# Reordering the tail of a mixer's input projection: value product by unit, sigmoid stores one tile later, value copies on VectorE

## The edit

Four things in this stage. The value product is computed unit by unit: all four token blocks with the first unit, then all four with the second, and the semaphore that releases the copies is raised once, after the last product. The copies of v from PSUM are made by VectorE in place of ScalarE, all four behind that one wait. ScalarE stores the decay sigmoids behind the fourth and fifth q/k copy in place of the third and fourth, and the rate sigmoids behind the sixth and seventh in place of the fifth and sixth. ScalarE computes the inverse norms of the keys after the split of the last unit, in place of ahead of the last q/k copy, and VectorE multiplies them in after its split of the last unit, in place of before; two of its four running sums come after the split of unit 10.

```diff
--- before.py
+++ after.py
@@ -351,15 +351,12 @@
         self.step(dve, dve.scalar_tensor_tensor(out=cum3, in0=ends, scalar=-0.5, in1=cum3, op0=ALU.mult, op1=ALU.add))
         self.step(dve, dve.tensor_tensor(sig3, cum3, sig3, ALU.subtract))
 
-    def unit_keys(self, dve):
-        kkn = self.H["kkn"]
+    def keys(self, dve):
+        kkn, rate = self.H["kkn"], self.H["rate"]
         dve.wait_ge(self.rstd, 1)
         for f in range(FT):
             self.step(dve, dve.scalar_tensor_tensor(out=kkn[:, f, :], in0=self.k[:, f, :], scalar=par_col(self.const, PARAM_AT["rw_k_k"] + f),
                                                     in1=kkn[:, f, :], op0=ALU.mult, op1=ALU.mult))
-
-    def keys(self, dve):
-        kkn, rate = self.H["kkn"], self.H["rate"]
         dve.wait_ge(self.stored, 2 * FT)
         for f in range(FT):
             x = self.tmp[:, f % 2, :]
@@ -427,35 +424,36 @@
                     if k + 2 < KC:
                         feats.turn(pe, k + 2)
                 n = 2
-                for i in range(1, FU):
+                for i in range(1, NU):
                     wts.wait(pe, i)
-                    for half in range(2):
-                        if n >= NBANK:
-                            done = n - NBANK + 1
-                            pe.wait_ge(mixed, min(done, RT))
-                            if done > RT:
-                                pe.wait_ge(qk_st, done - RT)
-                        split_product(pe, banks[n % NBANK][:, :], lambda k: wts.parts(i, k, slice(half * P, (half + 1) * P)),
-                                      lambda k: [x[:, k, :] for x in xnT], KC).then_inc(ready, 1)
-                        n += 1
-                        turn = (n - RT - 1) // 2
-                        for f in ((n - RT - 1) % 2 * 2, (n - RT - 1) % 2 * 2 + 1):
-                            if n > RT and turn == 0:
-                                early.sums(pe, f)
-                            elif n > RT and turn == 1:
-                                early.decay(pe, f)
-                            elif n > RT and turn == 2:
-                                early.rates(pe, f)
-                wts.wait(pe, FU)
-                pe.wait_ge(qk_st, 2 * FT)
-                for c, part in ((0, 0), (1, 0), (0, 1), (1, 1), (2, 0), (2, 1), (3, 0), (3, 1)):
-                    if (c, part) == (0, 1):
-                        wts.wait(pe, FU + 1)
-                    m = split_product(pe, vbank[c][:, part * UNIT:(part + 1) * UNIT],
-                                      lambda k: [x[:, k, c * P:(c + 1) * P] for x in xnT],
-                                      lambda k: wts.parts(FU + part, k, slice(0, UNIT)), KC)
-                    if part:
-                        m.then_inc(v_ready, 1)
+                    if i < FU:
+                        for half in range(2):
+                            if n >= NBANK:
+                                done = n - NBANK + 1
+                                pe.wait_ge(mixed, min(done, RT))
+                                if done > RT:
+                                    pe.wait_ge(qk_st, done - RT)
+                            split_product(pe, banks[n % NBANK][:, :], lambda k: wts.parts(i, k, slice(half * P, (half + 1) * P)),
+                                          lambda k: [x[:, k, :] for x in xnT], KC).then_inc(ready, 1)
+                            n += 1
+                            turn = (n - RT - 1) // 2
+                            for f in ((n - RT - 1) % 2 * 2, (n - RT - 1) % 2 * 2 + 1):
+                                if n > RT and turn == 0:
+                                    early.sums(pe, f)
+                                elif n > RT and turn == 1:
+                                    early.decay(pe, f)
+                                elif n > RT and turn == 2:
+                                    early.rates(pe, f)
+                    else:
+                        part = i - FU
+                        if part == 0:
+                            pe.wait_ge(qk_st, 2 * FT)
+                        for c in range(TT):
+                            m = split_product(pe, vbank[c][:, part * UNIT:(part + 1) * UNIT],
+                                              lambda k: [x[:, k, c * P:(c + 1) * P] for x in xnT],
+                                              lambda k: wts.parts(i, k, slice(0, UNIT)), KC)
+                            if c == TT - 1 and part == 1:
+                                m.then_inc(v_ready, 1)
 
             @block.gpsimd
             def _(pool):
@@ -502,19 +500,17 @@
                     act.wait_ge(ready, n + 1)
                     act.activation(qk[:, j, :], banks[n % NBANK][:, :], ACT.Copy,
                                    scale=HD ** -0.5 if j < FT else 1.0).then_inc(qk_st, 1)
-                    for f in (2 * (j % 2), 2 * (j % 2) + 1):
+                    pair = (0, 1) if j % 2 else (2, 3)
+                    for f in pair:
                         if j == 0:
-                            early.squares(act, f + 2)
-                        elif j in (2, 3):
+                            early.squares(act, f)
+                        elif j in (3, 4):
                             early.store_decay(act, f)
-                        elif j in (4, 5):
+                        elif j in (5, 6):
                             early.store_rate(act, f)
-                    if j == 6:
-                        early.inverse_norms(act)
-                wts.split_high(act, FU + 1)
-                for c in range(TT):
-                    act.wait_ge(v_ready, c + 1)
-                    act.activation(v[:, c, :], vbank[c][:, :], ACT.Copy).then_inc(v_st, 1)
+                for j in range(FU + 1, NU):
+                    wts.split_high(act, j)
+                early.inverse_norms(act)
 
             @block.vector
             def _(dve):
@@ -545,14 +541,18 @@
                 early.bound(dve, 2)
                 early.bound(dve, 3)
                 wts.split_low(dve, 9)
-                for f in range(FT):
-                    early.scan(dve, f)
+                early.scan(dve, 0)
+                early.scan(dve, 1)
                 wts.split_low(dve, 10)
+                early.scan(dve, 2)
+                early.scan(dve, 3)
                 early.centre(dve)
                 wts.split_low(dve, 11)
-                early.unit_keys(dve)
                 wts.split_low(dve, 12)
                 early.keys(dve)
+                dve.wait_ge(v_ready, 1)
+                for c in range(TT):
+                    dve.tensor_copy(v[:, c, :], vbank[c][:, :]).then_inc(v_st, 1)
 
 
 def split_product(pe, out, a, b, n):
```

## The program it belongs to

```python
u = rmsnorm(h, norm_mix_g) @ w_in              # (512, 1024) @ (1024, 3328)
q, k, v = split(u[..., :1536])                 # stick-breaking attention
# the other 1792 columns feed the RWKV-7 group, after the token shift:
um = uf + (token_shift(uf) - uf) * shift_mu    # r, k, v, xw, xa, xg
w_log = -softplus(-(w0 + tanh(xw) @ w2)) - 0.5
decay = exp(-exp(w_log))
a = sigmoid(a0 + xa @ a2)
kk = hs(k * k_k)
kk = kk * rsqrt(maximum(sum(kk * kk, -1), 1e-24))
k = k * (1.0 + (a - 1.0) * k_a)
```

## The kernel as it stood

| | before |
|---|---|
| time, median of 3 | 1440.73 us |
| time of the profiled execution | 1440.73 us |
| its span | 1439.0 us |
| TensorE matmul busy | 1280.1 us (89%) |
| VectorE busy | 568.4 us (40%) |
| ScalarE busy | 479.1 us (33%) |
| GpSimd busy | 139.4 us (10%) |
| mean granted TensorE clock | 0.946 of full speed |

### Its profile

How to read it: one execution, slowest core, us unless ns; L and a number is a source line. 1 busy time by engine, 2 the same in 40 slices (tenths; PEclk the granted TensorE clock), 3 DMA queues, 4 the chain that set the end, 5 groups by cost and what they waited for, 6 DMA issues and landing times. The chain is left out here.

```text
span 1439.0 us, 24362 instructions
## 1 busy us (share of the span) xinstructions
PE 1280.1 (89%) x10299; PEld 992.4 (69%) x10299; DVE 568.4 (40%) x1026; ACT 479.1 (33%) x808; POOL 139.4 (10%) x202
## 2 busy tenths in 40 slices
PE   5999979799969589987881999999989979899988
PEld 5886845599848455544441998888867868666668
DVE  3335422655462323321225323444448754522232
ACT  4333366602243301110114234555545534111130
POOL 4000023000000022322210001222100000000000
PEclk9999999999979789998895999999999989999999
DMA  4422000000148579999975545223161035113021
GB/s 147 124 88 88 1 1 0 9 4 4 61 139 320 193 254 389 386 384 394 404 296 185 139 139 103 89 89 91 55 88 59 31 142 184 57 59 117 0 68 50
DMA packets 92488, 195.53 MB, mean 136 GB/s; under 512 B 9510, under 2 KB 73084, under 8 KB 79452
## 3 DMA queue, kind: packets, MB, share of 16 engines
q1 hardware_dynamic: 86604, 183.48, 37.4%
q0 software_dynamic: 5200, 8.40, 1.8%
q10 hardware_dynamic: 576, 2.10, 0.4%
HBM read 184.74 MB, written 16.81 MB: 140 GB/s over the span
## 5 line engine op out<-in xcount | busy, mean ns | idle before, releaser
L1784 PE MATMUL hidden_ps<-w_gate,gathered_t 128*64 128x256 f32 x432 | 116.3, 430 | 24.4 <-DMA w_up<-exp_w_up_dram 24.4
L1784 PE MATMUL hidden_ps<-w_up,gathered_t 128*64 128x256 f32 x432 | 116.3, 430 | 0.0
L1784 PEld LDWEIGHTS hidden_ps<-w_gate,gathered_t 128*64 128x64 f32 x432 | 64.7, 155 | 62.8 <-issue 34.1
L613 DVE TENSOR_TENSOR w_in_low<-w_in_raw,w_in_high 128x2048 fp32r<-128x2048 f32 x20 | 45.8, 2292 | 116.8 <-ACT w_in_high L605 116.8
L565 PE MATMUL proj_ps<-block_in_high,w_in_low 128*128 128x512 f32 x232 | 90.5, 390 | 0.0
L565 PE MATMUL proj_ps<-block_in_low,w_in_high 128*128 128x512 f32 x232 | 90.5, 390 | 0.0
L565 PE MATMUL proj_ps<-block_in_high,w_in_high 128*128 128x512 f32 x232 | 90.4, 390 | 0.0
L1347 PE MATMUL wo_ps<-w_out_high,wo_x_high 128*128 128x256 f32 x256 | 75.2, 294 | 16.6 <-DVE w_out_low L613 16.6
L565 PE MATMUL gate_ps<-block_in_high,gate_w_high 128*128 128x512 f32 x192 | 79.6, 415 | 11.1 <-DVE gate_w_low L613 11.1
L565 PE MATMUL gate_ps<-block_in_low,gate_w_high 128*128 128x512 f32 x192 | 76.6, 399 | 0.0
L565 PE MATMUL gate_ps<-block_in_high,gate_w_low 128*128 128x512 f32 x192 | 76.4, 398 | 0.0
(11 more groups left out here) (457 smaller groups left out, 3102.7 us busy)
## 6 DMA issues: line engine op xcount, KB each, us to landing
w_gate<-exp_w_gate_dram SPq DMA_DIRECT2D x27, 1024.0 KB
w_up<-exp_w_up_dram SPq DMA_DIRECT2D x27, 1024.0 KB
w_down<-exp_w_down_dram SPq DMA_DIRECT2D x27, 1024.0 KB
w_in_raw<-w_in_dram SPq DMA_DIRECT2D x20, 1024.0 KB, 5.6
slot_scratch_and_keys<-w_in_dram SPq DMA_DIRECT2D x14, 1024.0 KB, 5.4
vb<-w_in_dram SPq DMA_DIRECT2D x6, 1024.0 KB, 5.6
gate_w_raw_odd<-w_in_dram SPq DMA_DIRECT2D x6, 1024.0 KB, 5.8
slot_scratch_and_keys<-exp_w_gate_dram SPq DMA_DIRECT2D x5, 1024.0 KB
```

Source lines behind the costliest of these rows:

```text
L613: dve.tensor_tensor(self.part[1][n % 2], self.slot(n), self.part[0][n % 2], ALU.subtract).then_inc(self.low, 1)
L1784: x = pe.matmul(g_bank[e % 2][a * CAP:(a + 1) * CAP, 0:DE], xT[e % 2][:, k, :], w[:, k, :], start=(k == 0), stop=(k == KC - 1))
```

## On the chip

New time over old: 1.0086, so slower.

The kernel after took 1450.98 us (median of 5 runs, 1449.13 to 1451.39), before 1440.73 us beside it; the ratio is 1.0086, with a 95% interval from 1.0067 to 1.0104. That is 10.25 us between the medians, and 12.4 us by the ratio, which goes over more executions, where 6.3 us were forecast. The profiled execution took 1456.26 us (span 1454.4 us). It is one of the longer ones: over all 30 executions, the kernel after took from 1448.87 to 1459.13 us, with a median of 1451.93 us.

What follows compares the result with a forecast made beforehand. The prediction took TensorE to bound the mixer's input projection. It added 4.5 us of waits and 2.1 us of end copies, less 0.3 us: 6.3 us on 1440.73 us, so 1447.0 us, range 1443.5 to 1449.5.

Steps and rivals of the forecast that it cites:

- Three waits of about 1.5 us, 4.5 us in all: At the fourth to sixth q/k tile, TensorE waits for the copy and one sigmoid store: about 1.5 us each, 4.5 us.
- The last q/k copy 0.3 us earlier: At the last q/k tile, ScalarE's copy no longer queues behind the inverse norms' exponential, saving about 0.3 us.
- The key features stay hidden: At the value product, later inverse norms cost nothing: key features end some 19 us after the last q/k copy, product about 23.
- 2.1 us for four copies behind the last product: At the stage's end, four VectorE copies of 0.69 us each replace one ScalarE copy of 0.60 us: 2.1 us more.
- No later work is resized, so the shift carries to the end: Behind the input projection, later stages keep their durations, so the 6.3 us shift reaches the kernel's end unchanged.
- a higher clock behind the shifted idle times: In later stages, shifted idle times raise the granted clock, giving 1441.5 us; chance of within 0.2% 0.09, faster 0.03.
- waits behind the stage would absorb the shift: In later stages, waits on weight transfers absorb the shift, giving 1441.5 us; chance of within 0.2% 0.09, faster 0.03.

## Afterwards

### Why the prediction was wrong

The forecast was 1447.0 us, slower by 6.3 us; measured were 1450.98 us. The direction and every place of cost within the stage were right; the largest of them was put at half of what it is, and one step, that nothing behind the stage would change, was wrong.

The main cause of the outcome is that the sigmoid stores come one q/k tile later. TensorE may not overwrite a feature bank before its sigmoid is stored, and the stores now stand behind the q/k copy of the very tile after which TensorE wants the bank. Moved late alone, with nothing else of the change, they made the kernel slower by a ratio of 1.0051 (1.0024 to 1.0078), 6.2 us; the change without them was slower by 1.0031 (1.0007 to 1.0054), 3.6 us. Together that is 1.0082, and the whole change measured 1.0086. The intervals are wide, and about 1.15 us of the first is a wait that the whole change doesn't have: with only the stores moved, the inverse norms of the keys still stand ahead of the last q/k copy.

- *Three waits of about 1.5 us, 4.5 us in all.* This is the term that was mis-sized. By a turn is meant the time from one q/k copy to the next, where TensorE takes two small products behind a tile. The waits are there, three times 1.26 us of shown idle time, and with TensorE kept busy in them by full-size products the three turns take 26.80 us for 22.72 before, so the waits by themselves cost 4.08 us. But the change made the turns take 31.50 us, 8.78 more. The other 4.70 us, for which the forecast had no term, is the granted clock, which fell from 1.00 to 0.50 behind each wait and stayed there for some 3.5 us, so that products of the next tile took 0.63 us in place of 0.39. Filling the waits kept the clock at 1.00 with the waits as long as in the kernel after. So the price of the wait is its length and also what the clock does behind it. The Trainium skill, TensorE: Matmul & The Clock Gate, section "A second HAM failure mode: psum-queue depth-cycling", tells of this kind: short idle times between groups of matmuls while banks are cycled, with the clock going up and down and throughput lost between bursts. This trace agrees, with 1.57 us lost behind a wait for 1.36 us waited. The profile of before already had a hint: from 184 to 200 us, behind short work and waits of several us, its granted clock was 0.79.
- *The last q/k copy 0.3 us earlier.* Right: 5.44 us behind the one before it, for 5.77.
- *The key features stay hidden.* Right: VectorE ended them at 184.6 us and was idle for 5.73 us before the value copies.
- *2.1 us for four copies behind the last product.* Right: 2.00 us more from the last q/k copy to the first score.
- *No later work is resized, so the shift carries to the end.* Wrong. In the profile of the kernel after, the stretch from the first score to the output projection takes 239.3 us for 236.0 before, at the same instructions. TensorE is idle for 2.91 us in place of 0.94 at the join, and the granted clock is 0.68 in the 3 us behind it. With the copies released bank by bank, the idle time at the join is 1.05 us, the stretch takes 236.0 us again, and the kernel measured 1.0044 in place of 1.0086. What is lost is the clock: over the stretch TensorE is busy for 204.5 us in place of 200.7, with the same number of products. The four copies and the idle time at the join don't bring that by themselves. In one profile of a kernel that had both (the small products of the turns moved into the middle of the next tile), TensorE was idle for 2.92 us at the join, the clock stayed at 1.00 behind it, and the stretch took 236.3 us. With the join filled by nine full-size products the first scores ran at full clock, 1.0 us sooner, but the clock then fell at a later wait, and the stretch stayed at 239.4 us. So the cause of the 3.3 us is the granted clock; why it falls at one wait or at another isn't settled.
- *The strongest way to the other side, a higher clock behind the shifted idle times.* The clock was the thing to watch, but in the other direction. The other way, that waits behind the stage would absorb the shift, isn't seen: in the profiles the output projection began 13.4 us later than before, and the end came 15.4 us later.

What stays open: why the clock falls behind one wait and not behind another. With the stores late and nothing else changed, two of the three waits of 1.26 us had the fall and the third did not, and a wait of 2.24 us ahead of the value product, with products on all 128 rows right behind it, had none. The Trainium skill, TensorE: Matmul & The Clock Gate, section "What's actually happening", states that the chip's look at the array's activity runs freely and isn't aligned to the kernel, so that the same kernel shows the change at different points. The traces fit that so far: a wait of 2.25 us for GpSimd in the attention left the clock at 1.00 in the kernel before, and a wait of 2.26 us at the same place was followed by a fall with the join filled. Whether full-size products right behind the wait keep the clock up isn't settled either. With the small products moved into the middle of the next tile, they did at all three waits in the profiled execution, but the nine others of that kernel took 3 to 11 us longer, at a mean granted clock of 0.941 to 0.946 for 0.952, and have no profile.

### What to carry to other kernels

Where TensorE is the bound and runs at full clock, look for the point where a store on another engine frees a bank, and on which side of the next tile's copy it stands: one place later in ScalarE's order put 1.36 us of waiting into each of three turns. Price a new wait of TensorE as the wait and a likely slow stretch behind it, here 1.36 and 1.57 us. Release the copies at a stage's end bank by bank, so that one and not four stands behind the last product: here that brought the ratio from 1.0086 to 1.0044, with the rest of the change in place. When a stretch of code that wasn't touched takes longer, compare TensorE's busy time and granted clock in it with those before: here 204.5 us for 200.7 with the same products told that it was the clock, and not a new wait.

### What the runs showed of the hardware

A wait of only 1.26 us on TensorE, between work that keeps it busy for 7 us and more, was followed by a fall of the granted clock to 0.50 in 8 of the 9 waits in the profiles of the three kernels that had it with two small products on 64 rows right behind it. Keeping TensorE busy in the wait with five products whose results are thrown away kept the clock at 1.00 in all three turns, and was worth 1.57 us a turn. An idle time of 2.9 us at the join was followed by the fall in the profiles of three kernels (granted clock 0.50 to 0.70 in the next 3 us; 239.3, 239.4 and 241.0 us to the output projection) and not in that of a fourth (1.00; 236.3 us). A wait of 2.24 us ahead of the value product, with products on all 128 rows behind it, was not followed by a fall.
